# Recurrence scan with its chunks pipelined: the tail, pair products and token transposes of neighbouring chunks set between the half levels of the inverse

**Trace summary.** One profiled execution on the slowest core, in us unless ns is written; L12 is line 12 of the kernel. 1 busy time (PEld: TensorE's weight loads), 2 busy tenths in 40 slices (PEclk: granted clock), 3 DMA queues, 4 the chain that ended last, 5 costly groups with the idle time before them and its releaser, 6 DMA issues. The chain is left out here.

```text
span 3416.2 us, 40767 instructions
## 1 busy us (share of the span) xinstructions
PE 3187.6 (93%) x14684; PEld 2509.6 (73%) x14684; DVE 1741.9 (51%) x3020; ACT 1082.6 (32%) x1540; POOL 471.7 (14%) x296
## 2 busy tenths in 40 slices
PE   8968899999999999999999998978888999999998
PEld 6622678878878888788888886667766778678886
DVE  4462449979935555444444445453325445444444
ACT  3142423234444333232223224231122324432223
POOL 0100005554532221000000000132210000000000
PEclk9985999999999999999999999888888999999999
DMA  4200224445555554433333332100002223123222
GB/s 141 72 0 11 87 80 135 134 136 203 230 201 202 187 196 141 148 117 117 119 110 106 107 116 90 56 9 1 1 1 87 98 88 130 43 76 98 92 92 74
DMA packets 105605, 352.94 MB, mean 103 GB/s; under 512 B 10241, under 2 KB 11137, under 8 KB 103970
## 3 DMA queue, kind: packets, MB, share of 16 engines
q1 hardware_dynamic: 105506, 351.65, 30.3%
HBM read 299.18 MB, written 52.43 MB: 103 GB/s over the span
## 5 line engine op out<-in xcount | busy, mean ns | idle before, releaser
L129 ACT ACTIVATE weights_hi<-weights_raw 128x1024 fp32r<-128x1024 f32 x459 | 478.3, 1052 | 775.1 <-PE psum L146 370.2
L160 PE MATMUL psum<-act_hi,weights_hi 128*128 128x512 f32 x1368 | 546.0, 399 | 32.6 <-DVE act_lo L348 15.6
L137 DVE TENSOR_TENSOR weights_lo<-weights_raw,weights_hi 128x1024 fp32r<-128x1024 f32 x399 | 503.5, 1269 | 90.1 <-ACT weights_hi L129 89.2
L160 PE MATMUL psum<-act_hi,weights_lo 128*128 128x512 f32 x1368 | 543.4, 397 | 0.0
L160 PE MATMUL psum<-act_lo,weights_hi 128*128 128x512 f32 x1368 | 543.4, 397 | 0.0
L146 PE MATMUL psum<-inner_hi,weights_hi 128*128 128x512 f32 x1280 | 507.0, 396 | 2.1 <-DVE inner_lo L1499 2.1
L146 PE MATMUL psum<-inner_hi,weights_lo 128*128 128x512 f32 x1280 | 506.2, 395 | 0.0
L146 PE MATMUL psum<-inner_lo,weights_hi 128*128 128x512 f32 x1280 | 506.2, 395 | 0.0
L160 PEld LDWEIGHTS psum<-act_hi,weights_hi 128*128 128x128 f32 x1368 | 259.0, 189 | 100.9 <-issue 35.5
L160 PEld LDWEIGHTS psum<-act_hi,weights_lo 128*128 128x128 f32 x1368 | 258.7, 189 | 62.2
L160 PEld LDWEIGHTS psum<-act_lo,weights_hi 128*128 128x128 f32 x1368 | 259.0, 189 | 61.9 <-issue 0.5
(11 more groups left out here) (352 smaller groups left out, 4574.9 us busy)
## 6 DMA issues: line engine op xcount, KB each, us to landing
weights_raw<-in_u_experts SPq DMA_DIRECT2D x256, 512.0 KB, 3.7
gates_dram<-gates_stage SPq DMA_DIRECT2D x8, 4096.0 KB, 12.1
gates_of_group<-gates_dram SPq DMA_DIRECT2D x16, 2048.0 KB, 11.4
weights_raw<-in_u_mlp SPq DMA_DIRECT2D x64, 512.0 KB, 3.5
ups_dram<-up_products SPq DMA_DIRECT2D x64, 256.0 KB, 2.2
up_group<-ups_dram SPq DMA_DIRECT2D x8, 2048.0 KB, 8.9
weights_raw<-in_u_in SPq DMA_DIRECT2D x24, 512.0 KB, 3.6
weights_raw<-in_u_merge SPq DMA_DIRECT2D x24, 512.0 KB, 3.6
```

What stands on the lines that cost most here:

```text
L129: self.nc.scalar.activation(self.hi[slot][:, :, :], self.raw[:, slot, :].rearrange("p (c n) -> p c n", c=C), ACT.Copy).then_inc(self.hi_re ...
L137: eng.tensor_tensor(self.lo[slot][:, :, :], self.raw[:, slot, :].rearrange("p (c n) -> p c n", c=C), self.hi[slot][:, :, :].bitcast(F32), ...
L160: mm = self.nc.tensor.matmul(out, w[slot][:, c, :], a[:, j, 0:tokens], start=first and n == 1, stop=last and n == 3 * len(chunks))
```

**Timings so far.**

| what | value |
|---|---|
| time, median of 3 runs | 3422.98 us (3422.95 to 3423.75) |
| the profiled execution's own time | 3418.02 us |
| its span | 3416.2 us, mean granted TensorE clock 0.95 |
| TensorE matmul busy | 3187.6 us, 93% of the span |
| VectorE busy | 1741.9 us, 51% |
| ScalarE busy | 1082.6 us, 32% |
| GpSimd busy | 471.7 us, 14% |

**Reference program.**

```python
def wkv7_scan(r, w, k, v, a, b):
    def step(state, inp):
        r_t, w_t, k_t, v_t, a_t, b_t = inp
        sa = jnp.einsum("bhvk,bhk->bhv", state, a_t)
        state = (state * w_t[:, :, None, :]
                 + sa[..., None] * b_t[:, :, None, :]
                 + v_t[..., None] * k_t[:, :, None, :])
        return state, jnp.einsum("bhvk,bhk->bhv", state, r_t)
    ...
    s0 = jnp.zeros((bsz, h, n, n), jnp.float32)
    _, ys = lax.scan(step, s0, xs)
```

**Modification.** The block of transposes goes. Each chunk's transposes of v and k (one piece) and of b (another) go to TensorE inside the scan, into buffers for one chunk. The chunks are pipelined: after each half level of chunk c (`s` counts the 12 half levels, the first products of a level being one half and the joins the other) each engine does one piece. Pieces 0 to 3 are `x0`, `sa`, `y` and state of chunk c-1, pieces 4 and 5 the first two pair products of chunk c+1, pieces 6 to 8 the other three of chunk c, pieces 9 and 10 the transposes of chunk c. The inverse, its transpose and the lower triangle get two buffers each. In the first chunk GpSimd masks the joining blocks before it builds the first inverse transpose. The matmuls' operands, sizes and types are the same.

```diff
-        v_t = sb("rwkv_v_by_token", [P, TT, T], F32, rwkv_stack)
-        k_t = sb("rwkv_k_by_token", [P, TT, T], F32, rwkv_stack)
-        b_t = sb("rwkv_b_by_token", [P, TT, T], F32, rwkv_stack)
-        with nc.Block() as block:
-            turns = [(dst, get, tile) for dst, get in ((v_t, lambda j: R(V_ + j)), (k_t, lambda j: R(K_ + j)), (b_t, lambda j: bb[:, j, :]))
-                     for tile in range(TT)]
...
-        PAIRS = 5
+        HALVES = 2 * LEVELS
...
+        INVERSE, LOWER, LAK, LRB, LRK = range(5)
+        pair_order = [(0, n) for n in range(5)]
+        for c in range(TT):
+            if c + 1 < TT:
+                pair_order += [(c + 1, INVERSE), (c + 1, LOWER)]
+            if c:
+                pair_order += [(c, LAK), (c, LRB), (c, LRK)]
+        def pairs_until(c, n):
+            return pair_order.index((c, n)) + 1
...
-            lak, lrb, lrk, low, inv, inv_t, prod, part = (sb(n, [P, 8, P], F32, local) for n in (
-                "chunk_lak", "chunk_lrb", "chunk_lrk", "chunk_l_t", "chunk_inverse", "chunk_inverse_t", "chunk_l_inverse", "chunk_l_part"))
+            lak, lrb, lrk, prod, part = (sb(n, [P, 8, P], F32, local) for n in (
+                "chunk_lak", "chunk_lrb", "chunk_lrk", "chunk_l_inverse", "chunk_l_part"))
+            lows, invs, invs_t = ([sb(n, [P, 8, P], F32, local) for _ in range(2)] for n in ("chunk_l_t", "chunk_inverse", "chunk_inverse_t"))
+            by_token = sb("rwkv_by_token", [P, 3, T], F32, local)
+            v_t, k_t, b_t = by_token[:, 0, :], by_token[:, 1, :], by_token[:, 2, :]
...
+            def pair_bank(n):
+                return 2 * (n % 2)
...
+                def pair(c, n):
+                    one, two = ((a_, b_), (b_, a_), (k_, a_), (b_, r_), (k_, r_))[n]
+                    for h in range(8):
+                        mm = nc.tensor.matmul(both(pair_bank(n))[:, at_head(h), :], one(h, c), two(h, c), start=True, stop=True)
+                    mm.then_inc(pair_mm.sem, 1)
...
+                def times_inverse(c, l):
+                    low, inv = lows[c % 2], invs[c % 2]
+                    for g in range(2):
+                        n = c * HALVES + 2 * l + g
+                        pe.wait_ge(part_ready.sem, n + 1)
+                        if l == 0:
+                            pe.wait_ge(inverse_first.sem, c + 1)
+                        else:
+                            pe.wait_ge(inverse_stepped.sem, (c * (LEVELS - 1) + l - 1) * 2 + g + 1)
+                        for h in range(g, 8, 2):
...
+                def after(c, s):
+                    if c:
+                        if s == 0:
+                            pe.wait_ge(pair_done.sem, pairs_until(c, LOWER) if c == 1 else pairs_until(c - 1, LRK))
+                            pe.wait_ge(tok_copied.sem, 2 * c)
+                            if c > 1:
+                                pe.wait_ge(state_done.sem, c - 1)
+                            x0_products(c - 1)
+                        if s == 1:
+                            pe.wait_ge(x0_copied.sem, c)
+                            pe.wait_ge(stepped.sem, HALVES * c)
+                            sa_products(c - 1)
+                        if s == 2:
+                            pe.wait_ge(sa_copied.sem, c)
+                            y_products(c - 1)
+                        if s == 3 and c < TT:
+                            state_products(c - 1)
+                    if c + 1 < TT:
+                        if s == 4:
+                            if c:
+                                pe.wait_ge(y_copied.sem, c)
+                            else:
+                                pe.wait_ge(pair_done.sem, pairs_until(0, LRK))
+                            pair(c + 1, INVERSE)
+                        if s == 5:
+                            if c:
+                                pe.wait_ge(state_step.sem, 2 * c - 1)
+                            pair(c + 1, LOWER)
+                    if 0 < c < TT:
+                        if s == 6:
+                            if c + 1 < TT:
+                                pe.wait_ge(pair_done.sem, pairs_until(c + 1, INVERSE))
+                            else:
+                                pe.wait_ge(y_copied.sem, c)
+                            pair(c, LAK)
+                        if s == 7:
+                            if c + 1 < TT:
+                                pe.wait_ge(pair_done.sem, pairs_until(c + 1, LOWER))
+                            else:
+                                pe.wait_ge(state_step.sem, 2 * c - 1)
+                            pair(c, LRB)
+                        if s == 8:
+                            pe.wait_ge(pair_done.sem, pairs_until(c, LAK))
+                            pair(c, LRK)
+                        if s == 9:
+                            pe.wait_ge(pair_done.sem, pairs_until(c, LRB))
+                            turn_vk(c, 2)
+                        if s == 10:
+                            pe.wait_ge(pair_done.sem, pairs_until(c, LRK))
+                            turn_b(c, 0)
+                pair(0, INVERSE)
+                pair(0, LOWER)
+                turn_vk(0, 4)
+                turn_b(0, 6)
+                for n in (LAK, LRB, LRK):
+                    pe.wait_ge(pair_done.sem, n - 1)
+                    pair(0, n)
+                pe.wait_ge(tok_copied.sem, 2)
+                for c in range(TT):
+                    for l in range(LEVELS):
+                        times_inverse(c, l)
+                        after(c, 2 * l)
+                        join(c, l)
+                        after(c, 2 * l + 1)
+                for s in range(3):
+                    after(TT, s)
...
+                def turned(c):
+                    b = 2 if c else 4
+                    act.wait_ge(tok_turned.sem, 2 * c + 1)
+                    nc.scalar.activation(by_token[:, 0:2, :], psum[:, b:b + 2, :], ACT.Copy).then_inc(tok_copied.sem, 1)
...
+                            act.wait_ge(times_l.sem, c * HALVES + 2 * l + g + 1)
...
+            @block.gpsimd
+            def _(pool):
+                def first(c):
+                    pool.wait_ge(pair_done.sem, pairs_until(c, LOWER))
+                    nc.gpsimd.tensor_tensor(invs_t[c % 2][:, :, :], lows[c % 2][:, :, :], mask(8, 8), ALU.mult).then_inc(unit_added.sem, 1)
+                    pool.wait_ge(unit_added.sem, c + 1)
+                    nc.gpsimd.tensor_tensor(invs_t[c % 2][:, :, :], invs_t[c % 2][:, :, :], mask(10, 8), ALU.add).then_inc(inverse_t_first.sem, 1)
+                def joining(c, l):
+                    for g in range(2):
+                        n = c * HALVES + 2 * l + g
+                        if n >= 2:
+                            pool.wait_ge(times_l.sem, n - 1)
+                        nc.gpsimd.tensor_tensor(half(part, g), half(lows[c % 2], g), mask(2 + l, 4), ALU.mult).then_inc(part_ready.sem, 1)
+                pool.wait_ge(chunk_masks_loaded.sem, 16)
+                for c in range(TT):
+                    if c:
+                        first(c)
+                    else:
+                        pool.wait_ge(pair_done.sem, pairs_until(0, LOWER))
+                    for l in range(LEVELS):
+                        joining(c, l)
+                        if l == 0 and c == 0:
+                            first(0)
+                def masked(c, n):
+                    dst, m = ((invs[c % 2], 9), (lows[c % 2], 0), (lak, 0), (lrb, 1), (lrk, 1))[n]
+                    dve.wait_ge(pair_mm.sem, pairs_until(c, n))
+                    nc.vector.tensor_tensor(dst[:, :, :], both(pair_bank(n)), mask(m, 8), ALU.mult).then_inc(pair_done.sem, 1)
+                def unit_diagonal(c):
+                    inv = invs[c % 2]
+                    dve.wait_ge(pair_done.sem, pairs_until(c, INVERSE))
+                    nc.vector.tensor_tensor(inv[:, :, :], inv[:, :, :], mask(10, 8), ALU.add).then_inc(inverse_first.sem, 1)
...
+                def after(c, s):
+                    if s == 3 and c:
+                        step_state(c - 1)
+                    if c + 1 < TT:
+                        if s == 4:
+                            masked(c + 1, INVERSE)
+                        if s == 5:
+                            masked(c + 1, LOWER)
+                            unit_diagonal(c + 1)
+                    if c:
+                        if s == 6:
+                            masked(c, LAK)
+                        if s == 7:
+                            masked(c, LRB)
+                        if s == 8:
+                            masked(c, LRK)
+                dve.wait_ge(chunk_masks_loaded.sem, 16)
+                masked(0, INVERSE)
+                masked(0, LOWER)
+                unit_diagonal(0)
+                for n in (LAK, LRB, LRK):
+                    masked(0, n)
...
+                        after(c, 2 * l)
...
+                            dve.wait_ge(joined.sem, c * HALVES + 2 * l + g + 1)
...
```

(179 more changed lines are left out.)

**Predicted.** Nothing runs beside the scan; TensorE's work bounds the levels, waits and half clock the stretches around them. Savings of 20 + 29 + 11 less 5 and 2 make 53 us: 3370 us predicted, range 3355 to 3392.

**Outcome.** Run time went down by 1.5%.

The changed kernel takes 3371.92 us (median of 4 runs, 3368.51 to 3372.54) against 3423.36 us (4 runs, 3422.95 to 3424.44): 51.4 us less, a ratio of 0.9847 with a 95% interval of 0.983 to 0.9864. The profiled execution of before, 3418.02 us, was quicker than its median, so the spans differ by less: 3416.2 against 3370.7 us, 45.5 us.

What follows compares the result with a forecast made beforehand.

Steps and rivals of the forecast that it cites:

- That TensorE bounds the levels, so that pieces between them cost their own matmul time: Later levels of the inverse: TensorE busy 10.00 of 10 us at clock 1.00, so pieces set between add their matmul time.
- That the pair products and first products, 13.95 us of chunk 1, need 7 when nothing is waited for, 20 us in three chunks: Pair products to first join: 13.95 us in chunk 1, some 7 without waits; 20 us saved in chunks 1 to 3.
- That a tail of 28.01 us needs 15.5, 12.5 us saved in each of chunks 1 and 2: Tail and handover, 28.01 us in chunk 1: 15.5 at full clock without three handovers, saving 12.5 in chunks 1 and 2 each.
- That the clock might give back 20 us: Uncertain term: if the tail's matmuls pull the clock down inside the pipeline too, about 20 us of the saving come back.
- The rival that ends slower: Clock stays at 0.50 through all three pipelined chunks, about 153 us of matmuls, ending near 3523 us; slower by over 0.2%: 0.03.
- That the start saves 11 us, the transposes cost 5 and GpSimd holds up chunk 1 by 2: Start of 25.73 us loses 11; three chunks' transposes between levels cost 5; GpSimd's first inverse transpose may delay chunk 1 by 2.
- The tail of chunk 0: Shorter tail of the first chunk, moved between the next chunk's levels: about 4 us saved.

**Why the gain came nearly as forecast, and which steps were off.**

The forecast was 53 us saved, 3370 us; 51.4 us were saved. The main cause is the order of the work at the handovers between chunks, and it acts in two ways of about equal size: TensorE's idle time in the scan fell by 25.9 us (3.4 of them at the start), and its busy time by 24.1 us, nearly all of it because less of the work runs at half clock (mean clock 0.82 before, 0.91 after). With the tail put back in one piece the kernel lost 18.1 us, with the first two pair products put back behind the last half level 32.4 us, with both 51.2 us, all of it. The earlier start was still there with both put back; what it and a shorter chunk 0 saved, 14.5 us together, was spent again on three pair products and the transposes between the levels, 4.6 us in each of three chunks.

**That TensorE bounds the levels, so that pieces between them cost their own matmul time.** Right: the changed kernel's chunk 2 takes 58.03 us with TensorE busy for 58.03.

**That the pair products and first products, 13.95 us of chunk 1, need 7 when nothing is waited for, 20 us in three chunks.** Right in size: five pair products of 1.09 us each and first products of 1.9 us make some 7.4. What makes this work is that GpSimd's chain behind the first two pair products now runs beside the matmuls of the last two levels (for chunk 1 from 2302.41 us, its first products start at 2308.48); with these products late, TensorE waited 8.5 us for GpSimd three times.

**That a tail of 28.01 us needs 15.5, 12.5 us saved in each of chunks 1 and 2.** This step failed in size. The pieces of chunk 1's tail take 6.16 (`x0`), 1.74 (`sa`), 7.52 (`y`) and 1.13 us (state), 16.55 in all, and the joins behind `x0` take 6.40 us instead of 3.58 because the clock is down: 19.4 us, so 8.6 saved, not 12.5, some 8 us short in the two chunks. Of the 3.9 us missing in this chunk 1.05 is the pieces' own time, and 2.8 the joins, for which the forecast's sum had nothing. The timeline of the changed kernel shows the fall in the middle of `x0` and the return:

```profile
2360.68 0.43 PE L1847 MATMUL psum<-rwkv_by_token,chunk_lak 128*128 128x64 f32 x2
...
2361.04 0.66 PE L1846 MATMUL psum<-state,rwkv_kk 64*128 64x64 f32 x2
...
2362.11 2.02 PE L1834 MATMUL psum<-chunk_inverse_t,chunk_l_inverse 128*128 128x128 f32 x8
...
2367.34 1.34 PE L1838 MATMUL psum<-chunk_l_inverse,chunk_inverse_t 128*128 128x128 f32 x8
...
2368.51 1.90 PE L1852 MATMUL psum<-chunk_x,chunk_inverse_t 128*128 128x64 f32 x16
...
2372.18 0.43 PE L1860 MATMUL psum<-rwkv_projections,state 64*64 64x128 f32 x2
```

The `x0` matmuls go from 0.36 us apart to 0.6 at 2361.04, 5.1 us after `x0` began (2355.95), and the joins are back at pace at 2367.8. TensorE was busy throughout, 10.00 of 10 us from 2360 to 2370 at a mean clock of 0.66: what fell was the clock, to its level of 1.2 GHz, while 64-column matmuls ran. In the kernel before the same fall comes 5 us into `x0` of chunk 1 and lasts through the tail; here the clock is back after 6.8 us, while the dense joins run. Over all traces it came 2.6 to 5.8 us after `x0` began, wherever the clock was full until then and `x0` held state matmuls. The Trainium skill ("TensorE: Matmul & The Clock Gate", Part 1) tells of two levels of TensorE's clock, set by how busy it has lately been; the traces agree on the levels, 0.50 and 1.00 in the windows, while the busy share of the profile was full at the fall, so that share does not show it coming.

**That the clock might give back 20 us.** Only 3 us in each of two chunks came back (part of the 19.4 us above), since the low stretches last some 6.8 us and not the 20 of a tail; about 3 us more went in chunk 0, where the first joins, behind a wait, take 6.51 us (2273.17 to 2279.68) instead of 3.58. The forecast's sum charged nothing for the clock. The rival that ends slower, 0.50 through all three chunks, did not come: the windows of chunks 1 to 3 have 1.00, 0.94 and 0.94.

**That the start saves 11 us, the transposes cost 5 and GpSimd holds up chunk 1 by 2.** 10.46 us were saved at the start; the transposes cost 1.31 us a chunk, 3.9 in all; the hold-up is 0.07 us of idle in chunk 1's stretch. The tail of chunk 0 saves 6.4 us (12.94 to 6.54) and not 4. The last three misses give back some 5.4 us of the 10.6 that the larger tails and the slow joins of chunk 0 lost. So the sum is nearer than its terms, and that is in part luck.

Left open: why the clock falls in `x0` and not in `y`, which has 64x64 operands too and ran 7.52 us at full clock in chunk 1's tail. Cutting `x0` into halves moved the low stretch with it and left the time at 3371.19 us.

**What to carry to other kernels.**

When chunks depend on each other only through a small state, look at the handover for two losses at once: idle time in front of the slow helper's chain, and the half clock of small matmuls that stand alone. Start the helper's chain from the middle of the chunk before, and lay small matmuls between dense ones; price them at the pace that the trace shows, and add the dense work behind them that runs at the lower clock. Before the gain of an earlier start is booked, see what ran in the shadow of the wait that it removes: here three pair products and the transposes then cost their own time.

**What the runs showed of the hardware.**

An operation of VectorE with both inputs in SBUF and one of GpSimd slowed each other down here. Groups of instructions in the scan: line, engine, operation, tiles and shapes, count; busy us, mean ns; idle before. The kernel before:

```profile
L1915 DVE TENSOR_TENSOR chunk_inverse<-chunk_inverse,chunk_masks 128x1024 f32<-128x1024 f32 x4 | 4.9, 1216 | 0.0
...
L1938 DVE TENSOR_TENSOR state<-state,mid_decay 128x256 f32<-128x256 f32 x3 | 1.3, 425 | 0.1
...
L1894 POOL TENSOR_TENSOR chunk_inverse_t<-chunk_l_t,chunk_masks 128x1024 f32<-128x1024 f32 x4 | 13.0, 3249 | 120.4 <-DVE chunk_l_t L1912 120.4
```

The changed kernel, where both VectorE operations run beside GpSimd's masks of the joining blocks, then a VectorE operation that reads PSUM, and GpSimd's first operation on the inverse transpose:

```profile
L2018 DVE TENSOR_TENSOR chunk_inverse<-chunk_inverse,chunk_masks 128x1024 f32<-128x1024 f32 x4 | 7.9, 1982 | 0.0
...
L2034 DVE TENSOR_TENSOR state<-state,mid_decay 128x256 f32<-128x256 f32 x3 | 4.1, 1375 | 0.1
...
L2013 DVE TENSOR_TENSOR chunk_lak<-psum,chunk_masks 128x1024 f32<-128x1024 f32 x4 | 4.9, 1216 | 1.8 <-PE psum L1796 1.8
...
L1987 POOL TENSOR_TENSOR chunk_inverse_t<-chunk_l_t,chunk_masks 128x1024 f32<-128x1024 f32 x4 | 9.4, 2354 | 0.0
```

The unit diagonal's add went from 1216 to 1982 ns and one multiply of the state from 425 to 1375 ns, while the masks that read a PSUM bank stayed at 1216; GpSimd's mask of the joining blocks went from 1268 to 1365 ns in the mean. In the kernel before it was GpSimd that lost: in chunk 1 the add began at 2326.96 us and kept its pace, GpSimd's first operation on the inverse transpose began beside it at 2327.12, and in the mean that operation took 3249 ns, against 2354 in the changed kernel. This 0.9 us lay in the wait at each handover; behind its first chunk the changed kernel waits for neither. The Trainium skill ("SBUF — State Buffer", Who interferes with whom) says that a VectorE instruction with two SBUF inputs contends with a GpSimd instruction that reads SBUF, and that one with a single SBUF input, outside its two-port modes, does not; the trace agrees in both.
